# Norm gain and offset moved from GpSimd to VectorE, fp32 router logits, x loaded first, last norm by halves

## The edit

GpSimd no longer computes in the norms; it only loads gains and offsets. The token form of x gets gain and offset in four passes on VectorE, placed behind the splits of the features. The router's logits are taken in fp32 from xn, so xn is not split there and the split of the router's weights goes. x is loaded ahead of the first weight unit, in two halves, and the last norm is done by halves, with the subtraction fused with the gain and the scale with the offset for token tile 0. The core of the diff:

```diff
--- before.py
+++ after.py
@@ buffers
+        route_gb = at("route_gb", [P, 2, D], F32, A0 + 24 * KIB)
+        x_scaled = at("x_scaled", [P, TT, D], F32, A0 + 40 * KIB)
...
-        w_rt2 = small("w_rt2", [P, KD, 2, EXPERTS], F32R)
@@ SyncE
-                if i == 1:
-                    sp.dma_start(x[:, :, :], t["x"].rearrange("o (t p) d -> p (o t) d", p=P)).then_inc(x_loaded, 16)
+                if i == 0:
+                    for c in range(2):
+                        cols = slice(512 * c, 512 * c + 512)
+                        sp.dma_start(x[:, :, cols], t["x"][:, :, cols].rearrange("o (t p) d -> p (o t) d", p=P))\
+                          .then_inc(x_loaded[c], 16)
...
                     elif prev is None and i == RAW:
-                        sp.wait_ge(ln_dve, 1)
-                        sp.wait_ge(ln_pool, 3 * DEPTH - 1)
+                        sp.wait_ge(*product((1, "xw", 3)))
...
             for i in range(TT):
-                sp.wait_ge(ln_dve, 2 + i)
-                if i:
-                    sp.wait_ge(ln_pool, 3 * DEPTH)
-                sp.dma_start(out[0, i * P:(i + 1) * P, :], x[:, i, :]).then_inc(out_sent, 16)
+                for h in range(2):
+                    sp.wait_ge(ln_out, 2 * i + h + 1)
+                    cols = slice(512 * h, 512 * h + 512)
+                    sp.dma_start(out[0, i * P:(i + 1) * P, cols], x[:, i, cols]).then_inc(out_sent, 16)
@@ GpSimd: gain_and_bias, layer_norm, the subtraction of xtok_hi, acc and the part of the last norm go; loads stay
-            def gain_and_bias(i):
-                link(pool.tensor_tensor(x[:, i, :], x[:, i, :], ln_gb[:, 0, :], ALU.mult))
-                return pool.tensor_tensor(x[:, i, :], x[:, i, :], ln_gb[:, 1, :], ALU.add)
...
-            for i in range(TT):
-                pool.wait_ge(xtok_hi_ready, i + 1)
-                link(pool.tensor_tensor(xtok_lo[:, i, :], x[:, i, :], xtok_hi[:, i, :].bitcast(F32), ALU.subtract))
-            pool.sem_inc(xtok_ready, 1)
...
-            pool.tensor_scalar(acc[:, :, :], x[:, :, :], ALPHA, None, ALU.mult).then_inc(acc_ready, 1)
...
@@ ScalarE, after the first three expert units
             for i in range(TT):
-                act.wait_ge(*((ln_dve, 1) if i == 0 else (ln_pool, 3 * DEPTH - 1)))
+                act.wait_ge(x_gained, i + 1)
                 act.activation(xtok_hi[:, i, :], x[:, i, :], ACT.Copy).then_inc(xtok_hi_ready, 1)
             act.wait_ge(top_ready, 1)
             act.activation(wts[:, :, 1], wts[:, :, 1], ACT.Exp).then_inc(exp_top, 1)
+            act.activation(acc[:, :, :], x[:, :, :], ACT.Copy, scale=ALPHA).then_inc(acc_ready, 1)
@@ VectorE
+            def gain_and_bias(n, j):
+                if j == 0:
+                    dve.wait_ge(ln_loaded, 32 * (n + 1))
+                    dve.wait_ge(*product(("xT",) + ((1, 0) if n == 2 else (n // 3, n % 3 + 1)) + (3,)))
+                v, i = divmod(j, 2)
+                ins = dve.tensor_tensor(x[:, i, :], x[:, i, :], ln_gb[:, v, :], (ALU.mult, ALU.add)[v])
...
@@ layer 1, behind the copy of bk
+                if l:
+                    for j in range(4):
+                        gain_and_bias(2, j)
...
                 layer_norm(3 * l, 4)
                 split_features(l, 1)
+                for j in range(4):
+                    rest_until(dense.before[(l, "xv", 0)] + min(j, 1) + SPLIT)
+                    gain_and_bias(3 * l, j)
                 rest_until(dense.before[(l, "xv", 1)] + SPLIT)
...
                 layer_norm(3 * l + 1, 4)
-                split_features(l, 2, ahead=2 if l else 1)
                 if l:
                     continue
+                split_features(l, 2, ahead=1)
...
+                    if 1 <= n <= 4:
+                        gain_and_bias(1, n - 1)
@@ VectorE, router
             dve.wait_ge(ln_loaded, 32 * (3 * DEPTH - 1))
-            link(dve.tensor_tensor(x[:, 0, :], x[:, 0, :], ln_gb[:, 0, :], ALU.mult))
-            dve.tensor_tensor(x[:, 0, :], x[:, 0, :], ln_gb[:, 1, :], ALU.add).then_inc(ln_dve, 1)
-            rest_units(None, 0, 2)
+            dve.wait_ge(dve_normed, 2 * (3 * DEPTH - 1))
+            dve.tensor_tensor(x_scaled[:, 0, :], x[:, 0, :], route_gb[:, 0, :], ALU.mult)
+            dve.wait_ge(act_normed, 2 * (3 * DEPTH - 1))
+            link(dve.tensor_tensor(x_scaled[:, 1, :], x[:, 1, :], route_gb[:, 0, :], ALU.mult))
+            dve.wait_ge(*product(("xT", 1, 2, 3)))
+            for i in range(TT):
+                dve.tensor_tensor(x[:, i, :], x_scaled[:, i, :], route_gb[:, 1, :], ALU.add).then_inc(x_gained, 1)
...
+            def token_rest(i):
+                dve.wait_ge(xtok_hi_ready, i + 1)
+                dve.tensor_tensor(xtok_lo[:, i, :], x[:, i, :], xtok_hi[:, i, :].bitcast(F32), ALU.subtract)\
+                   .then_inc(xtok_ready, 1)
+
+            token_rest(0)
             dve.wait_ge(step_done, route.step_no["ranks"] + 1)
...
             make_sel(0)
+            token_rest(1)
+            rest_units(None, 0, 1)
...
-            rest_units(None, 2, SPLIT)
             dve.wait_ge(step_done, route.step_no["dispatch"] + 1)
             for i in range(2):
                 dve.tensor_copy(xe_lo[:, 4 * i:4 * i + 4, :], bank[2 + i][:, :].rearrange("p (k s) -> p k s", k=4))\
                    .then_inc(drained[2 + i], 1)
+            rest_units(None, 1, SPLIT)
@@ VectorE, last norm (in place of layer_norm(5, 2, acc) and the passes behind it)
+            halves = [slice(0, 512), slice(512, 1024)]
+            dve.scalar_tensor_tensor(out=x[:, 0, halves[0]], in0=acc[:, 0, halves[0]], scalar=mv[:, 0, 0:1],
+                                     in1=last_gb[:, 0, halves[0]], op0=ALU.subtract, op1=ALU.mult)
...
+            for h in halves:
+                dve.scalar_tensor_tensor(out=x[:, 0, h], in0=x[:, 0, h], scalar=rstd[:, 0:1], in1=last_gb[:, 1, h],
+                                         op0=ALU.mult, op1=ALU.add).then_inc(ln_out, 1)
+            for j, h in enumerate(halves):
+                dve.wait_ge(act_normed, 2 * (3 * DEPTH - 1) + j + 1)
+                link(dve.tensor_tensor(x[:, 1, h], x[:, 1, h], last_gb[:, 0, h], ALU.mult))
+                dve.tensor_tensor(x[:, 1, h], x[:, 1, h], last_gb[:, 1, h], ALU.add).then_inc(ln_out, 1)
@@ TensorE, router logits
-            pe.wait_ge(router_ready, 1)
             E = EXPERTS
             for k in range(KD):
                 if k % 2 == 0:
-                    after(("xT", 1, 2, k // 2))
+                    pe.wait_ge(rounded, dense.rounded[("xT", 1, 2, k // 2)])
                 for i in range(TT):
-                    toks = slice(P * i, P * i + P)
                     b = route.bank["logits"][i][0]
-                    pe.matmul(bank[b][:, 0:2 * E], xT_hi[:, k, toks],
-                              w_rt2[:, k, :, :].rearrange("p a e -> p (a e)"), start=(k == 0), stop=False)
-                    last = pe.matmul(bank[b][:, 0:E], xT_lo[:, k, toks], w_rt2[:, k, 0, :],
-                                     start=False, stop=(k == KD - 1))
+                    last = pe.matmul(bank[b][:, 0:E], xn[:, k // 2, k % 2, P * i:P * i + P], w_rt[:, k, :],
+                                     start=(k == 0), stop=(k == KD - 1))
```

More of the change, by code:

```diff
@@ L48 @@
 RAW = 6
-POOL_PART = 640
 E_RAW = RAW + 1
@@ L399, in hybrid_layers @@
         drained = [sem(f"drained{i}") for i in range(8)]
-        x_loaded = sem("x_loaded")
+        x_loaded = [sem(f"x_loaded{i}") for i in range(2)]
         const_loaded = sem("const_loaded")
@@ L435, in hybrid_layers @@
         merged_ready = sem("merged_ready")
-        ln_dve = sem("ln_dve")
-        ln_pool = sem("ln_pool")
+        gained = sem("gained")
+        ln_out = sem("ln_out")
         xmax_ready = sem("xmax_ready")
@@ L446, in hybrid_layers @@
         top_ready = sem("top_ready")
-        router_ready = sem("router_ready")
         picked_ready = sem("picked_ready")
@@ L450, in hybrid_layers @@
         xtok_hi_ready = sem("xtok_hi_ready")
+        x_gained = sem("x_gained")
         xtok_ready = sem("xtok_ready")
@@ L595, in _ @@
             for i in range(TT):
-                sp.wait_ge(ln_dve, 2 + i)
-                if i:
-                    sp.wait_ge(ln_pool, 3 * DEPTH)
-                sp.dma_start(out[0, i * P:(i + 1) * P, :], x[:, i, :]).then_inc(out_sent, 16)
-            sp.wait_ge(out_sent, 16 * TT)
+                for h in range(2):
+                    sp.wait_ge(ln_out, 2 * i + h + 1)
+                    cols = slice(512 * h, 512 * h + 512)
+                    sp.dma_start(out[0, i * P:(i + 1) * P, cols], x[:, i, cols]).then_inc(out_sent, 16)
+            sp.wait_ge(out_sent, 16 * 2 * TT)
         @block.gpsimd
@@ L680, in _ @@
                 load(gain[:, :], t["gla_gain"][l:l + 1, :].to_broadcast((P, BRANCH)), gain_loaded)
-                if l:
-                    layer_norm(2, ("xT", 1, 0))
                 pool.wait_ge(*product((l, "ybT", 1)))
@@ L686, in _ @@
                 pool.wait_ge(*product((l, "branch", 1, 2)))
```

(73 more changed lines are left out.)

## What the kernel has to compute

```python
def layer_norm(x, g, b):
    xf = x.astype(jnp.float32)
    mu = jnp.mean(xf, -1, keepdims=True)
    var = jnp.mean(jnp.square(xf - mu), -1, keepdims=True)
    return ((xf - mu) * lax.rsqrt(var + LN_EPS) * g + b).astype(x.dtype)
...
    for l in range(DEPTH):
        h = hybrid_mixer(x, ...)
        x = layer_norm(alpha * x + h, ln1_g[l], ln1_b[l])
        h = cross_attention(x, mem, w_xq[l], w_xkv[l], w_xo[l])
        x = layer_norm(alpha * x + h, ln2_g[l], ln2_b[l])
        if l % 2 == 0:
            h = swiglu(x, w_ff_gu[l // 2], w_ff_d[l // 2])
        else:
            h = moe_swiglu(x, w_router[l // 2], b_router[l // 2], w_e_gu[l // 2], w_e_d[l // 2])
        x = layer_norm(alpha * x + h, ln3_g[l], ln3_b[l])
...
def moe_swiglu(x, w_router, b_router, w_gu, w_d):
    logits = (xt @ w_router).astype(jnp.float32) + b_router.astype(jnp.float32)
    top_logit, top_e = lax.top_k(logits, TOP_K)
    top_w = jax.nn.softmax(top_logit, axis=-1)
```

## The kernel as it stood

| | |
|---|---|
| median of 3 runs | 1997.38 us (1996.12 to 1997.67) |
| span of the profiled execution, its own time | 1995.9 us |
| TensorE busy | 1914.0 us (96%) |
| VectorE busy | 1484.8 us (74%) |
| ScalarE busy | 1130.7 us (57%) |
| GpSimd busy | 99.9 us (5%) |
| first weight product | starts at 14.01 us |
| last pass of the last norm on VectorE | ends at 1992.79 us |

### Profiler output for the unedited kernel

One profiled execution on the slowest core, in us unless ns is written; L12 is line 12 of the kernel. 1 busy time (PEld: TensorE's weight loads), 2 busy tenths in 40 slices (PEclk: granted clock), 3 DMA queues, 4 the chain that ended last, 5 costly groups with the idle time before them and its releaser, 6 DMA issues.

```text
span 1995.9 us, 29370 instructions
## 1 busy us (share of the span) xinstructions
PE 1914.0 (96%) x11642; PEld 1712.8 (86%) x11642; DVE 1484.8 (74%) x1204; ACT 1130.7 (57%) x906; POOL 99.9 (5%) x70
## 2 busy tenths in 40 slices
PE   8999999899989999998799999999999999999996
PEld 7999999899879999987678888888888888888885
DVE  4785674655556855664798988889888899888896
ACT  4543444333336444443476776767767677676773
POOL 3000020200022000011200000000000000000001
PEclk9999999899999999999699999999999999999998
DMA  9655544355555475542499999999999999999992
GB/s 263 197 179 185 192 151 145 135 183 185 190 164 169 133 214 182 190 148 85 151 345 334 351 372 350 356 348 352 368 351 353 351 351 373 341 355 355 357 366 102
DMA packets 297578, 512.56 MB, mean 257 GB/s; under 512 B 25096, under 2 KB 142264, under 8 KB 297488
## 3 DMA queue, kind: packets, MB, share of 16 engines
q1 hardware_dynamic: 293888, 501.25, 72.7%
q0 software_dynamic: 3200, 9.83, 1.6%
q10 hardware_dynamic: 400, 0.20, 0.0%
HBM read 509.80 MB, written 1.44 MB: 256 GB/s over the span
## 4 chain that ended last, share of the span: by engine, by line
PE 86%; DVE 8%; issue 3%; ACT 2%; DMA 0%; PEld 0%; DVEq 0%; PEldq 0%; SPq 0%; ACTq 0%
PE bank L1565 27%; PE bank L1567 26%; PE bank L1566 26%; DVE w_lo L1362 2%; PE bank L1881 2%; ACT w_hi L915 1%; DVE xT_hi L1016 1%; PE bank L1934 1%; DVE acc L1497 1%; PE bank L1779 1%; PE bank L1800 1%; ACT w_hi L728 0%; PE bank L1625 0%; DMA x<-x 0%; DVE eh L1488 0%
## 5 line engine op out<-in xcount | busy, mean ns | idle before, releaser
L1362 DVE TENSOR_TENSOR w_lo<-raw,w_hi 128x2048 fp32r<-128x2048 f32 x288 | 654.1, 2296 | 83.5 <-ACT w_hi L915 81.8
L915 ACT ACTIVATE w_hi<-raw 128x2048 fp32r<-128x2048 f32 x288 | 550.6, 1917 | 98.7 <-PE bank L1567 98.6
L1000 DVE TENSOR_TENSOR w_lo<-raw,w_hi 128x2048 fp32r<-128x2048 f32 (+1 forms) x141 | 326.4, 2317 | 317.0 <-ACT w_hi L728 316.2
L728 ACT ACTIVATE w_hi<-raw 128x2048 fp32r<-128x2048 f32 (+1 forms) x141 | 268.2, 1904 | 470.5 <-PE bank L1567 453.2
L1565 PE MATMUL bank<-xT_hi,w_hi 128*128 128x256 f32 x1200 | 347.4, 289 | 18.7 <-DVE xT_lo L1017 18.5
L1565 PE MATMUL bank<-w_hi,xe_hi 128*128 128x512 f32 x896 | 355.8, 397 | 5.5 <-DVE w_lo L1362 4.6
L1567 PE MATMUL bank<-w_hi,xe_lo 128*128 128x512 f32 x896 | 350.1, 391 | 0.0
L1566 PE MATMUL bank<-w_lo,xe_hi 128*128 128x512 f32 x896 | 349.7, 390 | 0.0
L1566 PE MATMUL bank<-xT_lo,w_hi 128*128 128x256 f32 x1200 | 343.4, 286 | 0.0
L1567 PE MATMUL bank<-xT_hi,w_lo 128*128 128x256 f32 x1200 | 343.2, 286 | 0.0
L1565 PEld LDWEIGHTS bank<-xT_hi,w_hi 128*128 128x128 f32 x1200 | 234.1, 195 | 23.4 <-issue 15.9
(11 more groups left out here) (326 smaller groups left out, 2701.6 us busy)
## 6 DMA issues: line engine op xcount, KB each, us to landing
raw<-w_e_gu SPq DMA_DIRECT2D x192, 1024.0 KB, 7.4
raw<-w_e_d SPq DMA_DIRECT2D x96, 1024.0 KB, 7.4
raw<-w_in SPq DMA_DIRECT2D x50, 1024.0 KB, 5.3
raw_more<-w_e_gu SPq DMA_DIRECT2D x32, 1024.0 KB, 7.4
raw<-w_ff_gu SPq DMA_DIRECT2D x22, 1024.0 KB, 5.1
raw<-w_xkv SPq DMA_DIRECT2D x16, 1024.0 KB, 5.4
raw_more<-w_e_d SPq DMA_DIRECT2D x16, 1024.0 KB, 7.3
raw<-w_ff_d SPq DMA_DIRECT2D x11, 1024.0 KB, 4.8
```

Of the source, the lines that this page charges most:

```text
L728: act.activation(w_hi[:, u % SPLIT, 0:f], raw[:, u % RAW, 0:f], ACT.Copy).then_inc(hi_ready, 1)
L915: act.activation(w_hi[:, u % SPLIT, :], place, ACT.Copy).then_inc(hi_ready, 1)
L1000: dve.tensor_tensor(w_lo[:, u % SPLIT, 0:f], raw[:, u % RAW, 0:f], w_hi[:, u % SPLIT, 0:f].bitcast(F32), ALU.subtract).then_inc(lo_ready, 1)
L1362: dve.tensor_tensor(w_lo[:, u % SPLIT, :], expert_raw(i)[1], w_hi[:, u % SPLIT, :].bitcast(F32), ALU.subtract).then_inc(lo_ready, 1)
```

## Timing with the edit

Faster: a run takes 1.8% less time than it did.

| | before | after |
|---|---|---|
| median | 1997.53 us (4 runs) | 1961.35 us (4 runs, 1961.04 to 1964.69) |
| ratio to before, 95% interval | | 0.9823 [0.9811, 0.9835] |
| span of the profiled execution | 1995.9 us | 1959.6 us |
| TensorE busy | 1914.0 us | 1907.7 us |
| VectorE busy | 1484.8 us | 1465.2 us |

VectorE took over work of GpSimd, among it sixteen passes over x for the four norms that end neither at the router nor at the output, and is nonetheless busy 19.6 us less.

What follows compares the result with a forecast made beforehand. The prediction took TensorE, 96% busy, to bound the kernel, so only its idle and slow-clock stretches could be won. Terms 9 + 12 + 13.5 + 2 - 0.5 = 36 us gave 1961.5 us, range 1952 to 1974.

Steps and rivals of the forecast that it cites:

- idle stretches at three hand-overs: Dense layers' norm hand-overs: without GpSimd beside the splits, feed-forward wins 8.5 us plus 0.5 for the clock, cross attentions 12 us.
- The gain and offset passes: Norms: the new VectorE passes, 1.2 us each, lie behind the splits and should cost nothing.
- The router: Router: logits from xn, with weight splits and GpSimd's interference off the chain to the selection, win 13.5 us.
- the start of the logits: Router: logits from xn can run from 943.9 us, after TensorE had waited 7.56 us for the last split.
- The 32 records of the logits: Router: the logits, 16 fp32 products at half clock, end near 950.7 us; 6.8 us reckoned.
- the way from the logits to the first expert product: Router: logits end near 950.7 us, dispatch starts at 955.7, first expert at about 964.5; 13.8 us reckoned.
- The end: Last norm: fused passes by halves and no joint work with GpSimd win 2 us.
- The start: Kernel start: the first weight unit lands behind x, but its split precedes that of x; 0.5 us lost.
- Nothing later gives it back: Experts: they wait for TensorE's slots and not for transfers, so the 36 us won earlier stay won.

## Afterwards

### Why the time came out as predicted, and which terms were off

The main cause of the 36 us is that GpSimd no longer works on the memory beside VectorE. The changed kernel runs at 0.9823 of the kernel before; with GpSimd made to read and write beside the splits at three places, for a product that nobody uses, it runs at 0.9934, so about 22 of the 36 us are lost again, and the splits take 2.6 to 2.7 us as in the kernel before instead of 0.4 and 0.7. Another 4.4 us are shown in the router, by one pass put back on GpSimd alone. Some 6 us more in the router rest on VectorE operations that were longer beside GpSimd in the kernel before, read from traces and not tried alone.

- **TensorE bounds the kernel and its idle stretches at three hand-overs were forecast at 9 us (feed-forward) and 12 us (two cross attentions).** Measured 9.4 and 12.65 us. The mechanism and the sizes held: with GpSimd's useless passes added, feed-forward and the two cross attentions took 207.03, 112.47 and 107.63 us, against 206.54, 112.49 and 107.28 before the change.
- **The gain and offset passes, now on VectorE behind the splits, should cost nothing.** Nearly so: the stretch of layer 1 that takes four of them ahead of its attention grew by 0.44 us.
- **The router was forecast at 13.5 us.** Measured 12.73, a near hit in which errors offset each other. The step that missed is the start of the logits: the prediction let them run as soon as the transposes had ended, 4.33 us behind the norm's first pass, and they wait for xn. After the change TensorE stood 2.02 us until ScalarE had written xn and so emptied the bank that the logits reuse, and the first logit product came 6.59 us behind the norm, 2.3 later than reckoned. The 32 records of the logits then took 5.76 us where 6.8 were reckoned at half clock, as the clock was not at half throughout (0.70 of full from 925 to 930 us), which gave 1.0 back, and the way from the logits to the first expert product took 13.3 us where 13.8 were reckoned. The 1.0 was luck: the same records took 6.04 to 7.00 us in the five other kernels that keep these logits.
- **What in the router did it.** Mostly the same conflict, not the fp32 logits. Up to the first logit product 5.3 us were won. With the split of xn put back in front of the logits they started 7.24 us behind the norm against 6.59 without it, and 11.87 in the kernel before: dropping the split gave 0.65 and the quiet of GpSimd, with what else changed there, 4.6. In the trace before, two of VectorE's splits beside GpSimd's passes took 2.72 and 2.58 us in place of 0.69 and 0.42, 4.2 us more. From the first logit product to VectorE's reading of the logits 3.0 us were won. 1.2 of them are the clock, as the logits took 6.99 us at 0.50 before and 5.76 at 0.62 after, and 1.8 are that VectorE no longer has two weight splits ahead of its reading. These took 6.63 us between them beside GpSimd's subtractions and 2.29 each elsewhere, so without GpSimd, by an estimate from these times, they would have ended before the logits; their move was not tried alone. From there to the end of picked 4.55 us were won, and with one pass alone put back on GpSimd (acc, x times a constant) a cast of 16 elements on VectorE took 4.53 us in place of 0.17 and that part 4.4 us more.
- **The end was forecast at 2 us.** Measured 2.64, stores included. What the halves, the fused operations and the end of the joint work with GpSimd each gave, no run shows.
- **The start was forecast as a loss of 0.5 us.** This term was mis-sized: 1.45 us up to the first norm. The reason given held (the first weight unit lands behind x, and its rounding starts at 10.42 us in place of 7.13, so that the first weight product starts at 16.05 in place of 14.01), but the size was taken from the splits and not from the landing. Part of it varies from run to run: in the four other kernels with the same start the first norm came at 263.09 to 263.57 us, 2.0 to 2.5 behind the kernel before. Putting x back behind the first weight unit, still in halves, did not win it back: the first weight product started at 12.60 us and the first norm came 3.9 us later than in the changed kernel, as TensorE stood 6.07 us for a result that had to wait for the fourth weight unit, which landed late for a reason that no run shows.
- **Nothing later gives it back.** It held: the experts took 1006.31 us against 1006.67.

That the median (1961.35 us) met the forecast (1961.5) within 0.2 us is partly luck, beyond the clock of the logits: the router and the start fell short by 0.77 and 0.95 us, and the end and the dense stretches gave 0.64 and 1.07 us more than forecast; the small rest comes from stretches with no term in the sum.

The conflict is told by the Trainium skill in SBUF — State Buffer, section "SBUF: two separate sides": VectorE and GpSimd share a pair of ports as an exclusive lock, held for a whole instruction, and the loser blocks. The traces agree: a cast that started 0.9 us after a GpSimd pass of 5.37 us ended 0.04 us behind it.

### What to carry to other kernels

Before giving a side job to GpSimd, look at what VectorE does in those microseconds: if it reads two operands from memory or casts there, each of its instructions can last as long as the GpSimd instruction that it meets, here four times its own time for a subtraction of 512 columns, six times for a cast of them and 27 times for a cast of 16. An engine that is busy 5% of the span can so be the main cost of a hand-over, and its price is read from the longest against the median duration of one and the same VectorE operation. Moving such work onto the busier engine, but behind the operations that TensorE waits for, cost 0.4 us in one stretch and won 22 us in three.

### What the runs showed that was not expected

- Kind matters as much as presence. When GpSimd only filled a spare tile beside the splits, the subtraction of two tiles stayed at 0.69 us, while the cast took 1.38 to 2.01 us; beside passes in which GpSimd also read, both took 2.6 to 2.7. Fills of about 10 us in each place cost nothing in the cross attentions and 5.4 us in the feed-forward hand-over.
- A faster first product is no faster start. The first weight product moved from 16.05 to 12.60 us when x was loaded behind the first weight unit, and the first norm moved from 262.54 to 266.47 us.
- The clock came back at one place in some runs and not in others. At the start of layer 1, after an idle time of 4.11 us in both kernels, it stood at 0.66 and then 1.00 in two stretches of 5 us in the kernel before, and at 0.52 and 0.50 after the change, all but at the lower level of 1.2 GHz. In rows of the kernel before, of the changed one, and of the changed one with GpSimd's useless reading passes elsewhere (columns: stretch, its length, busy time of PE, PEld, DVE, ACT and POOL, clock, DMA share, GB/s):

```profile
580.00:585.00 5.00, 3.28 (x16) 2.91 (x16) 4.93 (x8) 4.61 (x9) 2.89 (x3) 0.66 0.10 16
585.00:590.00 5.00, 4.48 (x31) 3.90 (x32) 4.39 (x7) 1.61 (x3) 2.92 (x5) 1.00 0.91 277
```

```profile
565.00:570.00 5.00, 2.86 (x14) 2.89 (x15) 4.55 (x10) 3.46 (x7) 1.66 (x2) 0.52 0.00 0
570.00:575.00 5.00, 4.39 (x21) 4.02 (x20) 4.86 (x9) 2.96 (x6) 3.00 (x4) 0.50 0.75 245
```

```profile
587.00:592.00 5.00, 3.97 (x26) 2.99 (x25) 4.86 (x9) 2.61 (x5) 2.71 (x3) 0.91 0.80 255
```

The code at this place is the same in all kernels from the changed one on, so the change did not decide it. From the norm to the next landmark, kT of layer 1, the three in which the clock was back at 0.91 to 0.98 in the second stretch took 16.40 to 16.71 us, and the three in which it stayed at 0.50 took 17.29 to 17.70. The changed kernel is one of the latter, so its 17.29 us beside 17.68 before hide a loss of 0.6 to 0.9 us to the clock.
